# Attention prologue: the first tile's projections completed first, and queries and keys projected two tiles ahead

### Which function is being tuned?

```python
# x: (1, 1024, 1024); 8 attention heads of 64; chunks of 64, each sees itself and 8 chunks before
xn = rms_norm(h, mix_norm_g)
proj = xn @ w_in
qa, ka, va, qb, kb, vb, gb, qc = jnp.split(proj, splits, axis=-1)
qah = rms_norm(split_heads(qa, A_HEADS), qn_a)
kah = rms_norm(split_heads(ka, A_HEADS), kn_a)
out_a = merge_heads(chunked_relpos_attention(qah, kah, split_heads(va, A_HEADS), rel_bias))
...
h = h + jnp.concatenate([out_a, out_b, out_c], axis=-1) @ w_out
hn = rms_norm(h, ffn_norm_g).reshape(b * s, d)
h = h + hierarchical_moe(hn, ...)
# chunked_relpos_attention, per head:
scores = jnp.einsum('bhcqd,bhckd->bhcqk', qc, kb).astype(jnp.float32) * (dh ** -0.5)
scores = scores + bias[None, :, None]
scores = jnp.where(valid[None, None, :, None, :], scores, NEG_INF)
probs = jax.nn.softmax(scores, axis=-1).astype(v.dtype)
out = jnp.einsum('bhcqk,bhckd->bhcqd', probs, vb)
```

### What was edited?

It has four parts.

- The first tile's Q, K and V sums take all of each weight slice, with only the second tile's Q beside them; the second tile's K comes after that, and its V is split into groups of 3, 3 and 2 slices that follow the turns QT0, QT1 and KT0 of the first tile. The scores of the first two heads come before KT1.
- Q and K of a tile are projected two tiles ahead and not one: the third tile's Q comes before the loop, its K in the last step of tile 0, later Q in step 4 and K in step 7. V and the turns stay one tile ahead. The order in which `PJ` is used is a list of turns (`InTurn`).
- The squares get a buffer for each of Q and K. GpSimd squares the keys before it scales the queries at the start; in the loop the norm of the queries is made in steps 5 and 6 two tiles ahead, that of the keys in steps 1 and 2 one tile ahead.
- The loads and splits of `x` are one tile earlier, and the stores of the output stand later in the DMA issuing queue.

```diff
             self.wait_free(eng, t - 1, self.order(t - 1)[-1])
+class InTurn:
+    def __init__(self, c, name, turns, by_dve):
+        self.turns, self.by_dve = turns, by_dve
+        self.full, self.hi, self.lo = c.sem(f"{name}_full"), c.sem(f"{name}_hi"), c.sem(f"{name}_lo")
+    def wait_full(self, eng, t, f):
+        eng.wait_ge(self.full, self.turns.index((t, f)) + 1)
+    def wait_hi(self, eng, t, f):
+        eng.wait_ge(self.hi, self.turns.index((t, f)) + 1)
+    def wait_free(self, eng, t, f):
+        at = self.turns.index((t, f))
+        if f in self.by_dve:
+            eng.wait_ge(self.lo, len([g for _, g in self.turns[:at + 1] if g in self.by_dve]))
+        else:
+            eng.wait_ge(self.hi, at + 1)
+    def wait_before(self, eng, t, f):
+        at = self.turns.index((t, f))
+        if at:
+            self.wait_free(eng, *self.turns[at - 1])
 def wait_apart(eng, sem, value, passed):
...
         xb, xT = t_("x", [P, D]), t_("xt", [P, KD * P])
         xTh, xTl = t_("xth", [P, 2, KD * P], F32R), t_("xtl", [P, 2, KD * P], F32R)
         qH, qL = t_("qh", [P, AH, P], F32R), t_("ql", [P, AH, P], F32R)
-        qk, qkn, sq = t_("qk", [P, 2, AW]), t_("qkn", [P, 2, AH, 2, HD]), t_("sq", [P, AW])
+        qk, qkn, sq = t_("qk", [P, 2, AW]), t_("qkn", [P, 2, AH, 2, HD]), t_("sq", [P, 2, AW])
         junk = t_("junk", [P, D], BF16)
         place_p = nc.sbuf_base
         Pr, PTs = t_("p", [P, 2, WIN * P]), t_("pt", [P, 2, WIN * P])
...
         Q, K, QT0, V_, KT0, QT1, KT1 = range(7)
         QTS, KTS = (QT0, QT1), (KT0, KT1)
         EARLY = 2
-        pj = Filled(c, "a_pj", 7, [QT0, KT0, QT1, KT1], early=([QT0, QT1, KT0, KT1], [QT0, KT0, QT1, KT1]))
+        FIRST = [(0, QT0), (0, QT1), (0, KT0), (0, KT1), (2, Q)]
+        SLOTS = [None, (1, V_), (1, QT0), (1, KT0), (2, Q), (1, QT1), (1, KT1), (2, K)]
+        def pieces(t, h):
+            if SLOTS[h] is None:
+                return []
+            tile, f = t + SLOTS[h][0], SLOTS[h][1]
+            return [(tile, f)] if tile < NT and (tile, f) not in [(1, V_), (2, Q)] else []
+        pj = InTurn(c, "a_pj", FIRST + [p for t in range(NT) for h in range(AH) for p in pieces(t, h)], QTS + KTS)
         p_full, p_hi = c.sem("a_p_full"), c.sem("a_p_hi")
         BANKS = ((c.bank[1], c.bank[0], c.bank2[2][:, 0:512]), (c.bank2[0][:, 0:512], c.bank2[1][:, 0:512], c.bank2[2][:, 512:1024]))
-        TAKEN = [(0, Q), (0, K), (0, V_), (1, V_), (1, Q), (1, K)]
+        TAKEN = [(0, Q), (0, K), (0, V_), (1, Q), (1, K), (1, V_)]
         s_ = lambda name: c.sem("a_" + name)
         const_in, rev_in, ext_out, bias_in = map(s_, ("const_in", "rev_in", "ext_out", "bias_in"))
         x_in, xt_hi, xt_lo = map(s_, ("x_in", "xt_hi", "xt_lo"))
...
-        PIECES = [Q, K, QT0, V_, KT0, QT1, KT1, None]
-        def pieces(t, h):
-            return [(t + 1, PIECES[h])] if t + 1 < NT and PIECES[h] in pj.order(t + 1) else []
         def group(f):
             j = f in (QT1, KT1)
...
             load_rows(0)
             sp.dma_start(rev[:], d["rel_bias"]).then_inc(rev_in, 16)
             W.load(sp, range(4, KD))
+            load_turned(2)
+            load_rows(1)
             sp.wait_ge(ext_set, 1)
             sp.dma_start(d["ext_dram"], ext[:]).then_inc(ext_out, 16)
             sp.wait_ge(ext_out, 16)
...
                 sp.wait_ge(mix_done, t + 1)
                 sp.dma_start(d["mix"][t * P:(t + 1) * P, 0:AW], mixt[:, t % 2, :]).then_inc(mix_out[t % 2], 16)
-            for t in range(1, NT):
-                if t >= EARLY:
-                    load_turned(t)
+            load_rows(2)
+            for t in range(3, NT):
+                load_turned(t)
                 load_rows(t)
-                if t >= 2:
-                    store(t - 2)
-            store(NT - 2)
-            store(NT - 1)
+                if t >= 4:
+                    store(t - 4)
+            for t in range(NT - 4, NT):
+                store(t)
             for i in range(2):
                 sp.wait_ge(mix_out[i], 16 * (NT // 2))
...
                 pool.wait_ge(msx_done, t + 1)
                 pool.tensor_tensor(rx[:, t:t + 1], msx[:, t:t + 1], mhalf[:, 0:1], ALU.pow).then_inc(rx_done, 1)
+            def head_squares(t, i):
+                n = 2 * t + i + 1
+                wait_taken(pool, t, (Q, K)[i])
+                if n >= 3:
+                    pool.wait_ge(ssh_done, n - 2)
+                pool.tensor_tensor(sq[:, i, :], qk[:, i, :], qk[:, i, :], ALU.mult).then_inc(sq_done, 1)
             def head_scale(t, i):
                 n = 2 * t + i + 1
-                wait_taken(pool, t, (Q, K)[i])
-                if n >= 2:
-                    pool.wait_ge(ssh_done, n - 1)
-                pool.tensor_tensor(sq[:], qk[:, i, :], qk[:, i, :], ALU.mult).then_inc(sq_done, 1)
                 pool.wait_ge(ssh_done, n)
                 pool.tensor_scalar(msh[:, i, :], ssh[:, i, :], 1.0 / HD, EPS, ALU.mult, ALU.add).then_inc(msh_done, 1)
                 pool.wait_ge(msh_done, n)
                 pool.tensor_tensor(rh[:, i, :], msh[:, i, :], mhalf[:], ALU.pow).then_inc(rh_done, 1)
-            for t in range(EARLY):
-                x_scale(t)
-            for t in range(NT):
-                if t >= EARLY:
-                    x_scale(t)
-                head_scale(t, 0)
-                head_scale(t, 1)
+            x_scale(0)
+            head_squares(0, 0)
+            head_squares(0, 1)
+            head_scale(0, 0)
+            x_scale(1)
+            head_scale(0, 1)
+            head_squares(1, 0)
+            head_scale(1, 0)
+            x_scale(2)
+            head_squares(1, 1)
+            head_scale(1, 1)
+            for t in range(NT - 2):
+                head_squares(t + 2, 0)
+                if t + 3 < NT:
+                    x_scale(t + 3)
+                head_scale(t + 2, 0)
+                head_squares(t + 2, 1)
+                head_scale(t + 2, 1)
         @block.scalar
         def _(act):
...
             def take(t, f):
-                if f not in pj.by_act:
-                    return
                 pj.wait_full(act, t, f)
                 if f in (Q, K):
                     act.wait_ge(rx_done, t + 1)
...
                 W.split_hi(act, k)
                 if k == 5:
                     sum_squares(0)
+            take_early(0, Q)
+            take_early(0, K)
+            take_early(0, V_)
+            split_x(2)
             sum_squares(1)
-            for t, f in TAKEN[:4]:
-                take_early(t, f)
+            take_early(1, Q)
             act.wait_ge(gq8_set, 1)
-            take_early(1, Q)
             take(0, QT0)
+            take_early(1, K)
+            sum_squares(2)
             take(0, QT1)
-            take_early(1, K)
             take(0, KT0)
-            take(0, KT1)
+            take_early(1, V_)
             exps(0)
             exps(1)
+            take(0, KT1)
+            take(2, Q)
             for t in range(NT):
                 for h in range(AH):
                     n = t * AH + h
...
                         take(tile, f)
                     if n + 2 < N:
                         exps(n + 2)
-                    if h == 1 and t + 2 < NT:
-                        split_x(t + 2)
-                    if h == 3 and t + 2 < NT:
-                        sum_squares(t + 2)
+                    if h == 2 and t + 3 < NT:
+                        split_x(t + 3)
+                    if h == 3 and t + 3 < NT:
+                        sum_squares(t + 3)
                     if not short:
                         for tile, f in pieces(t, h):
                             take(tile, f)
...
         def _(pe):
             def fill(t, f):
-                pj.wait_before(pe, t, f, t == 0)
+                pj.wait_before(pe, t, f)
                 if f in (Q, K, V_):
                     if f == Q:
                         pe.wait_ge(xt_lo, t + 1)
...
                                    start=b == 0, stop=b == last, skip_group_check=True)
                 mm.then_inc(pv_done, 1)
+            def early(t, f, k):
+                j = (Q, K, V_).index(f)
+                cols = slice(j * AW, (j + 1) * AW)
+                mm = product(pe, BANKS[t][j][:], (xTh[:, t, k * P:(k + 1) * P], xTl[:, t, k * P:(k + 1) * P]),
+                             (W.h[:, k, cols], W.l[:, k, cols]), k == 0, k == KD - 1)
+                if k == KD - 1:
+                    mm.then_inc(p_full, 1)
             for k in range(KD):
+                if k < EARLY:
+                    pe.wait_ge(xt_lo, k + 1)
                 pe.wait_ge(W.lo, k + 1)
-                for t in range(EARLY):
-                    if k == 0:
-                        pe.wait_ge(xt_lo, t + 1)
-                    for j in range(3):
-                        cols = slice(j * AW, (j + 1) * AW)
-                        mm = product(pe, BANKS[t][j][:], (xTh[:, t, k * P:(k + 1) * P], xTl[:, t, k * P:(k + 1) * P]),
```

(54 more changed lines are left out.)

### Where does the old version spend its time?

How to read it: one execution, slowest core, us unless ns; L and a number is a source line. 1 busy time by engine, 2 the same in 40 slices (tenths; PEclk the granted TensorE clock), 3 DMA queues, 4 the chain that set the end, 5 groups by cost and what they waited for, 6 DMA issues and landing times.

```text
span 1379.2 us, 18192 instructions
## 1 busy us (share of the span) xinstructions
PE 1201.7 (87%) x6200; PEld 1008.2 (73%) x6200; DVE 876.3 (64%) x1088; ACT 722.4 (52%) x840; POOL 354.6 (26%) x374
## 2 busy tenths in 40 slices
PE   5679999995499999489982999999999999999993
PEld 4468888894388888378872788887777777777872
DVE  4245555554534443346655888889888888888871
ACT  4234554454433332132221877777777777777761
POOL 0222211100233342201122332233333333332320
PEclk9769999998799999589985999999999999999996
DMA  6101111005512210156524899999999999999971
GB/s 241 67 28 50 39 39 39 9 9 202 180 62 77 85 62 24 36 196 214 202 90 144 309 375 371 365 358 352 359 372 351 362 352 358 363 364 362 357 259 21
DMA packets 60946, 279.34 MB, mean 203 GB/s; under 512 B 15184, under 2 KB 16992, under 8 KB 36320
## 3 DMA queue, kind: packets, MB, share of 16 engines
q1 hardware_dynamic: 51168, 261.85, 50.6%
q0 software_dynamic: 9728, 16.82, 4.9%
HBM read 265.75 MB, written 29.65 MB: 214 GB/s over the span
## 4 chain that ended last, share of the span: by engine, by line
DMA 25%; PE 17%; DVE 8%; issue 5%; ACT 3%; POOL 0%; SPq 0%; DVEq 0%; POOLq 0%; ACTq 0%
DMA weights_raw<-w_gate_dram 23%; PE pair L98 5%; PE pair L99 5%; PE pair L100 5%; DVE expert_l L1704 4%; DVE e_xtl L1920 3%; ACT e_xth L1819 2%; PE pair L1443 1%; PE bank L1478 1%; DMA e_xg<-hn_dram,e_ix 1%; PE pair L1865 0%; DMA e_ident<-ident_dram 0%; ACT expert_h L1700 0%; POOL row_dram L1376 0%; DMA row_ids<-row_dram 0%
## 5 line engine op out<-in xcount | busy, mean ns | idle before, releaser
L1704 DVE TENSOR_TENSOR expert_l<-weights_raw,expert_h 128x2048 fp32r<-128x2048 f32 x192 | 429.1, 2285 | 23.1 <-ACT expert_h L1700 22.8
L1700 ACT ACTIVATE expert_h<-weights_raw 128x2048 fp32r<-128x2048 f32 x192 | 365.9, 1914 | 132.6 <-DMA weights_raw<-w_gate_dram 79.7
L98 PE MATMUL pair<-expert_h,e_xth 128*128 128x512 f32 x512 | 207.1, 404 | 25.5 <-DVE e_xtl L1920 25.4
L100 PE MATMUL pair<-expert_h,e_xtl 128*128 128x512 f32 x512 | 201.6, 394 | 0.0
L99 PE MATMUL pair<-expert_l,e_xth 128*128 128x512 f32 x512 | 201.4, 393 | 0.0
L98 PEld LDWEIGHTS pair<-expert_h,e_xth 128*128 128x128 f32 x512 | 97.2, 190 | 54.4 <-issue 30.2
L1795 POOL DMA_INDIRECT out_dram<-e_y,e_ix_y x32 | 98.8, 3086 | 145.1 <-ACT e_y L1829 144.0
L100 PEld LDWEIGHTS pair<-expert_h,e_xtl 128*128 128x128 f32 x512 | 96.9, 189 | 22.2
L99 PEld LDWEIGHTS pair<-expert_l,e_xth 128*128 128x128 f32 x512 | 97.0, 190 | 18.8
L98 PE MATMUL pair<-expert_h,e_hth 128*128 128x512 f32 x256 | 103.4, 404 | 7.7 <-DVE e_htl L1924 7.7
L99 PE MATMUL pair<-expert_l,e_hth 128*128 128x512 f32 x256 | 101.1, 395 | 0.0
(11 more groups left out here) (282 smaller groups left out, 2354.9 us busy)
## 6 DMA issues: line engine op xcount, KB each, us to landing
weights_raw<-w_gate_dram SPq DMA_DIRECT2D x64, 1024.0 KB, 12.6
weights_raw<-w_up_dram SPq DMA_DIRECT2D x64, 1024.0 KB, 12.8
weights_raw<-w_down_dram SPq DMA_DIRECT2D x64, 1024.0 KB, 13.0
a_raw<-w_in_dram SPq DMA_DIRECT2D x8, 768.0 KB, 10.6
weights_raw<-w_in_dram SPq DMA_DIRECT2D x8, 640.0 KB, 5.8
a_xt<-x_turned_dram SPq DMA_DIRECT2D x8, 512.0 KB, 4.0
a_x<-x_dram SPq DMA_DIRECT2D x8, 512.0 KB, 4.7
b_xt<-x_turned_dram SPq DMA_DIRECT2D x8, 512.0 KB, 3.4
```

What stands on the lines that cost most here:

```text
L98: pe.matmul(out, ah, bh, start=first, stop=False, skip_group_check=True)
L100: return pe.matmul(out, al, bh, start=False, stop=last, skip_group_check=True)
L1700: act.activation(self.part(self.h, j), self.part(self.raw, j), ACT.Copy).then_inc(self.hi[j], 1)
L1704: eng.tensor_tensor(self.part(self.l, j), self.part(self.raw, j), self.part(self.h, j).bitcast(F32), ALU.subtract).then_inc(self.lo[j], 1)
```

### How fast was the old version?

| | |
|---|---|
| median of 3 runs | 1378.19 us (1376.23 to 1381.26) |
| the profiled execution's own time | 1381.01 us |
| its span | 1379.2 us |
| mean granted TensorE clock | 0.930 |
| TensorE matmul busy | 1201.7 us (87%) |
| VectorE busy | 876.3 us (64%) |
| ScalarE busy | 722.4 us (52%) |
| GpSimd busy | 354.6 us (26%) |

### What was predicted before the run?

The prediction took TensorE's 21 us of idleness in the attention stage's first 95 us as what could be won, falling to about 8. Gains of 13 + 3 - 1 = 15 us gave 1363 us, range 1356 to 1372.

### Faster or slower?

The kernel needs nearly the same time, 0.42% less.

The changed kernel takes 1374.55 us (median of 16 runs, 1369.14 to 1376.70) against 1378.97 us for the kernel before (16 runs beside it, 1376.23 to 1383.81). The ratio is 0.9958, 95% interval 0.9946 to 0.9971: about 4 to 7 us faster. The profiled execution took 1372.14 us, with a span of 1370.3 us and a mean granted clock of 0.937.

The account below looks back on a forecast made before the run.

Parts of the forecast that it names:

- Idleness of the start: First 95 us of the attention stage: TensorE's 21 us of idleness was to fall to about 8, 13 us gained.
- hidden norm chain: First tile's queries and keys squared, summed, scaled, normed before turning (9.7 us waiting): 48 second-tile matmuls, about 10 us, cover it.
- products in the sparse stretch: 48 third-tile Q and K matmuls, about 10 us, brought in to hide the first scores' maxima and exponentials.
- 3 us by the clock: If the granted clock comes back earlier, work between 80 and 95 us shrinks by about 3 us more.
- One us for new small waits in the loop: 1 us subtracted from the gain for new small waits; TensorE was taken as already full in the middle.
- No loss in the last two tiles: Last tile keeps TensorE full, 5.00 of 5 us from 290; emptying the tile before of Q and K products costs nothing.
- The gain goes through to the end: All that follows waits for the attention stage's end, so its gain of 15 us reaches the kernel's total.
- The other side: Clock still falls, 48 moved matmuls run at half clock, 10 us more; turns wait in every tile; about 1378 us.

### Why was the prediction wrong?

The forecast was 1363 us, a gain of 15 us, in a range from 1356 to 1372; measured are 1374.55 us and a gain of 4 to 7 us. The direction held, the size did not; that the time would come out within 0.5% had been given a chance of 0.11. The main cause: the new order in the loop over the tiles and heads gives back about 8 us of what the new start wins, because the turn of the keys now stands in the step right behind that of the queries, in the same bank, while VectorE norms the keys before it frees that bank. With one product put between the two turns, and the norm moved behind the low half, the loop takes 213.15 us for 222.65 (from the first tile's output to the last one's) and the kernel 1361.28 us. Either edit by itself is worth much less: with the product between the turns alone the loop takes 217.64 us (the kernel 1367.52), with the norm moved alone 223.45 us (1374.17).

- **Idleness of the start: 13 us gained by the hidden norm chain and products in the sparse stretch, and 3 us by the clock.** This held as a sum. At the first tile's output the changed kernel is 12.5 us ahead with a product of 5.6 us more done: 18.1 us in one profiled execution, 14.4 in another, for 16. Up to that point TensorE idles 22.9 us (86.17 - 63.23 busy) for 35.1 (98.68 - 63.54), 12.2 less for the forecast 13 (0.6 of it because the first matmul starts earlier, which varies from execution to execution); and it has done 5.6 us more of work in 0.3 us less of busy time, so 5.9 us come from the clock, for 3. In the other execution these are 11.3 and 3.1 us; it took 1374.42 us, nearer the median.

  The parts: the first tile's order alone brings its output 15.3 us forward, and the kernel takes 1364.56 us. With TensorE's order at the start put back, so that only Q and K two tiles ahead are left, the first output comes at 99.88 us (98.68 before) with 5.6 us more done, 4.4 us ahead, and the kernel takes 1383.77 us. The clock did come back, from 0.50 to 0.69 between 60 and 80 us and from 0.63 to 0.93 between 80 and 100. One part didn't come: the third tile's products were to hide the first scores' maxima and exponentials, but from 40 to 98 us TensorE waits 3.4 us for the probabilities and their copies, 2.6 us before. With the first tile's order alone it is 6.6 us, so these products hide only what that order lays bare. And 48 matmuls are 11.2 us of work by their spacing, not about 10; the sum did not use this figure.
- **One us for new small waits in the loop.** This is the term that failed: it was 8.2 us. Its excess of 7.2 us is most of the 9 us by which the gain over all runs (ratio 0.9958, 5.8 us) falls short; most of the rest is the start, 14.4 for 16 us in the execution nearer the median. I had read that TensorE is full in the middle and concluded that an order with the same matmuls keeps it full. But it was full because nearly every handover of the one bank was covered. A turn leaves the bank only after ScalarE's copy and VectorE's subtraction, 3.0 us after its start in tile 2 of the changed kernel (126.22 to 129.24), 1.2 of it VectorE's norm; with the low half taken first it was 2.1 us (124.66 to 126.80). In tiles 1 to 6 TensorE idles 10.3 us for 3.9, and in tile 1 two waits of 1.30 and 1.05 us are followed by matmuls at the lower level: 29.70 us busy for 28.10. I listed which pieces moved and never asked, slot by slot, who uses the bank next and what stands ahead in VectorE's queue.
- **No loss in the last two tiles.** The outcome is right, but the row was misread: the 5.00 of 5 us from 290 lie in the last tile but one, whose output comes at 301.75 us. The last tile itself is busy 16.16 of 16.92 us. The last tile takes 16.91 us for 16.92, and the one ahead of it 26.90, which is 32.47 less the 5.6 us product that is gone.
- **The gain goes through to the end.** Right: after the attention stage 1060 to 1061.5 us follow in both kernels.
- **The other side (the moved matmuls run at the lower clock and turns meet waits in every tile).** Half of it was what happened: the waits came in tiles 1 to 6. The clock played a small part in the loop (1.6 us).

All turns and products of the loop share one bank of 512 columns, which each of them fills, so each new user waits: in tile 2 the key turn starts 0.05 us after VectorE leaves the bank. The Trainium skill's page "PSUM — Partial Sum Buffer" ("Summary: rules for kernel authors") says to aim a matmul at another bank while one is being read. The trace agrees in that the one bank is what is waited for. What two engines in one bank at once would do, no run here shows.

On the pace of the moved products the Trainium skill's page "TensorE: Matmul & The Clock Gate" ("Back-to-back issue gap") gives, for a single matmul by itself at 2.4 GHz, 2.5 ns on top of the columns, 0.216 us for 512 columns, and about 0.131 us as measured in a stream where each matmul has its weight load. The trace has such a stream and agrees with neither: its matmuls start 0.233 us apart, and 0.233 us is what is used here.

Two executions of the changed kernel differ by 3.7 us at the first output: 0.9 us by the start of the first matmul, 1.3 us by its first matmuls, of which more start 0.43 us apart and not 0.233 in one of them, 1.5 us by a clock that fell behind a wait of 2.43 us in one of them. What stays open: of the kernel before there is one trace only, so how much its first output varies isn't known. A second bank for the turns wasn't tried.

### What carries over to other kernels?

When pieces that share one buffer are put in a new order, write down for each neighbouring pair how long the first holds the buffer (all its readers, and whatever stands ahead of them in their queues) and what the filling engine has to do meanwhile; a full engine says nothing about the next order. Put long pieces, whose readers are few, between short ones with two readers, and let the reader that frees the buffer go ahead of work that nobody needs yet. When a change has two halves, time each alone: here the first tile's order was worth 14 us and two tiles ahead cost 5 us. With its slots put right the second may be worth some 3 us on top of the first (1361.28 for 1364.56 us, four runs each, whose intervals against the kernel before overlap); that isn't shown beyond the noise.

### What did the runs show of the hardware?

- The same idle time can go with a fallen clock or not. Behind 2.42 us of idleness one execution kept the granted clock at 1.00, and behind 2.43 us another, at the same place of the same program, went to 0.79 from 55 to 60 us, which is the lower of the two levels (1.2 for 2.4 GHz) for part of it. The product behind the wait took 1.5 us longer there.
- In the middle of a stage that was thought full, the clock fell after waits of 1.30 us (up to 95.70) and 1.05 us (up to 98.42): in the window from 98.40 to 102 us it is 0.53 and the matmuls' busy time in that tile is 1.6 us longer. The second execution did the same (0.54 from 102 to 105.6 us, behind the same two waits). With the turns apart the same tile ran at 1.00.
- In the two traced executions of the changed kernel the loop of the attention stage takes 222.65 and 222.76 us, while the first 90 us differ by 3.7 us. In this kernel a change in the loop can be judged by the trace far more finely than by the time of the whole.
